# Input projections dealt anew between two attentions, and the second attention's outputs split pair by pair

**Profiler page.** How to read it: one execution, slowest core, us unless ns; L and a number is a source line. 1 busy time by engine, 2 the same in 40 slices (tenths; PEclk the granted TensorE clock), 3 DMA queues, 4 the chain that set the end, 5 groups by cost and what they waited for, 6 DMA issues and landing times.

```text
span 1698.4 us, 29872 instructions
## 1 busy us (share of the span) xinstructions
PE 1593.1 (94%) x11762; PEld 1472.4 (87%) x11762; DVE 969.3 (57%) x1764; ACT 686.5 (40%) x1296; POOL 630.1 (37%) x346
## 2 busy tenths in 40 slices
PE   6899998878999999999999999979799999999998
PEld 4788887666999999999987888857589999999998
DVE  6557756763666436616767667657456661663461
ACT  4334453454344324414444345535434441442342
POOL 4223231322744433343452323223255344334332
PEclk9899999988999999999999999989999999999999
DMA  6222220111323333333233232111222233323233
GB/s 186 79 81 83 64 57 26 45 45 39 98 77 88 88 87 88 88 87 88 75 92 103 68 95 54 42 32 45 65 63 78 85 88 88 88 86 88 87 87 94
DMA packets 242179, 131.43 MB, mean 77 GB/s; under 512 B 10303, under 2 KB 236591, under 8 KB 242039
## 3 DMA queue, kind: packets, MB, share of 16 engines
q1 hardware_dynamic: 242038, 129.52, 26.7%
HBM read 117.59 MB, written 11.62 MB: 76 GB/s over the span
## 4 chain that ended last, share of the span: by engine, by line
PE 68%; DVE 15%; ACT 6%; issue 3%; DVEq 3%; POOL 2%; ACTq 1%; DMA 0%; SPq 0%
PE g_ps L1154 13%; PE g_ps L1155 12%; PE g_ps L1158 12%; PE a_ps L1155 7%; PE a_ps L1154 7%; PE a_ps L1158 7%; DVE score L722 1%; ACT work L965 1%; PE a_ps L1245 1%; POOL w_lo L1671 1%; DVE a_ps L1647 1%; DVE top L719 1%; PE a_ps L676 1%; DVE score L1595 1%; DVE va L1465 1%
## 5 line engine op out<-in xcount | busy, mean ns | idle before, releaser
L1671 POOL TENSOR_TENSOR w_lo<-raw,w_hi 128x1024 fp32r<-128x1024 f32 (+2 forms) x210 | 503.5, 2398 | 724.2 <-ACT w_hi L872 724.2
L1154 PE MATMUL g_ps<-h_hi,w_hi 128*128 128x272 f32 (+1 forms) x1632 | 458.4, 298 | 16.8 <-DVEq L1554 11.9
L1155 PE MATMUL g_ps<-h_lo,w_hi 128*128 128x272 f32 (+1 forms) x1632 | 447.5, 292 | 0.0
L872 ACT ACTIVATE w_hi<-raw 128x1024 fp32r<-128x1024 f32 (+2 forms) x210 | 217.3, 1035 | 469.8 <-PE g_ps L1158 336.2
L1158 PE MATMUL g_ps<-h_hi,w_lo 128*128 128x272 f32 (+1 forms) x1632 | 342.6, 291 | 0.0
L1154 PEld LDWEIGHTS g_ps<-h_hi,w_hi 128*128 128x128 f32 (+1 forms) x1632 | 312.4, 191 | 26.9 <-DVEq L1554 14.1
L1155 PEld LDWEIGHTS g_ps<-h_lo,w_hi 128*128 128x128 f32 (+1 forms) x1632 | 312.0, 191 | 1.3 <-issue 0.5
L1158 PEld LDWEIGHTS g_ps<-h_hi,w_lo 128*128 128x128 f32 (+1 forms) x1632 | 259.2, 190 | 0.0
L1563 DVE SCALAR_TENSOR_TENSOR wts<-work,par,wts 128x546 f32<-128x546 f32 x176 | 201.7, 1146 | 99.3 <-ACT wts L1049 92.2
L1154 PE MATMUL a_ps<-h_hi,w_hi 128*128 128x272 f32 x704 | 190.4, 288 | 0.0
L1155 PE MATMUL a_ps<-h_lo,w_hi 128*128 128x272 f32 x704 | 190.1, 288 | 0.0
(11 more groups left out here) (233 smaller groups left out, 2796.9 us busy)
## 6 DMA issues: line engine op xcount, KB each, us to landing
raw<-in_w_up SPq DMA_DIRECT2D x88, 512.0 KB, 3.8
raw<-in_w_in SPq DMA_DIRECT2D x56, 512.0 KB, 3.8
raw<-in_w_down SPq DMA_DIRECT2D x32, 512.0 KB, 3.8
raw<-in_w_out SPq DMA_DIRECT2D x16, 512.0 KB, 3.8
raw<-in_w_down SPq DMA_DIRECT2D x16, 384.0 KB, 3.5
x_nat<-in_x_prompt SPq DMA_DIRECT2D x4, 512.0 KB, 5.9
strip<-bias_line SPq DMA_DIRECT2D x8, 256.0 KB
out_p_av<-v_nat SPq DMA_DIRECT2D x4, 512.0 KB, 5.5
```

The costliest lines, as they stand in the source:

```text
L872: act.activation(w_hi[:, n % SPLIT, 0:kt, 0:c], raw[:, n % RAW, 0:kt, 0:c], ACT.Copy).then_inc(hi_done, 1)
L1154: pe.matmul(g[0:c, a, 0:HALF], w_hi[:, s, j, 0:c], xh[:, mov], start=(j == 0), stop=False)
L1155: pe.matmul(g[0:c, a, 0:HALF], w_hi[:, s, j, 0:c], xl[:, mov], start=False, stop=False)
L1671: pool.tensor_tensor(w_lo[:, s, 0:kt, 0:c], raw[:, n % RAW, 0:kt, 0:c], w_hi[:, s, 0:kt, 0:c].bitcast(F32), ALU.subtract).then_inc(lo_done, 1)
```

**Old kernel.**

| | before |
|---|---|
| time, median of 3 runs | 1702.29 us (1701.92 to 1702.5) |
| profiled execution: time / span | 1700.19 us / 1698.4 us |
| mean granted TensorE clock | 0.979 of full |
| TensorE busy | 1593.1 us (94%) |
| VectorE busy | 969.3 us (57%) |
| ScalarE busy | 686.5 us (40%) |
| GpSimd busy | 630.1 us (37%) |
| DMA | 131.43 MB, mean 77 GB/s |
| chain that ended last | TensorE 68%, VectorE 15%, ScalarE 6% |

**Computes.**

```python
for l in range(2):
    h = rms_norm(x, norm1[l])
    a_q, a_k, a_v, b_q, b_k, b_v, i_q, i_k, i_w = split_cols(h @ w_in[l], PROJ_SPLITS)   # 8 heads of 64 in A and in B
    b_q, b_k = rms_norm(b_q, q_norm[l]), rms_norm(b_k, k_norm[l])                        # per head
    o_a = stick_breaking(a_q, a_k, a_v)              # z -> log-sigmoids, reversed cumsum over keys, exp, @ v
    o_b = indexed_sparse_attention(b_q, b_k, b_v, i_q, i_k, i_w, rel_bias)  # top-k keys by indexer, biased softmax, @ v
    x = x + concat(o_a, o_b) @ w_out[l]
    u = rms_norm(x, norm2[l]) @ w_up[l]              # then causal depthwise conv of width 3
    a, g = split(conv(u))
    x = x + (silu(g) * a) @ w_down[l]
```

**Modification.** In `a_phase`, the units bv 1 and bv 2 leave; bq 1 is finished there, the whole of bk 1 and the first half of bq 2 come in, and bq 0 moves up to heads 4 and 5, which keep two halves each instead of three. In `b_phase` the steps are written out one by one: bk 1 is normed in step 0, the keys of pairs 2 and 3 are written after steps 6 and 10 (before: after steps 7 and 11 had begun), bv 1 and bv 2 are projected here, steps 14 and 15 have no half, and the first halves of wo 0 and 1 go behind the last step. The prompt columns of an output tile of the second attention are split four steps later than its last logits, while other pairs run; only the 32 sample columns of these four tiles are left for the end (`OS`). For this the high halves get storage of their own over buffers that are idle then. The sample queries are copied by ScalarE (`QS`) instead of VectorE.

```diff
@@ -123,7 +123,7 @@
-    fill = [("aq", 1), ("ak", 1), ("aq", 2), ("ak", 2), ("aq", 3), ("ak", 3), ("bv", 0), ("bv", 1), ("bv", 2)]
+    fill = [("aq", 1), ("ak", 1), ("aq", 2), ("ak", 2), ("aq", 3), ("ak", 3), ("bv", 0), ("bq", 0)]
     halves = [half for u in fill for half in product(*u)]
     turn, leave = [("T", "av", PAIRS - 1), ("T", "ak", 0)], []
@@ -149,15 +149,17 @@
         s += [("AZ", h), ("AP", h)] + ([("AW", h // 2 - 1)] if h % 2 == 0 and h else []) + take() + take() + left() + [("TOPK", 1 + h % 2), ("AS", h)]
         s += (turned() if h % 2 == 0 else []) + [("AX", h)] + (turned() if h % 2 == 0 else [])
-        s += take() + (left() if h % 2 else [])
+        if h < 4:
+            s += take() + (left() if h % 2 else [])
         if h == NH - 3:
             s += turned()
     assert not halves and not leave
-    bq, bk, bq1 = product("bq", 0), product("bk", 0), product("bq", 1)
-    s += [("AZ", 6), ("AP", 6), ("AW", 2)] + turn + [bq[0], bq[1], ("E", "bq", 0), ("S", "bq", 0), ("AS", 6), ("AX", 6)]
-    s += [("N", "bq", 0), ("Y", "bq", 0), bk[0], ("M", "bq", 0), ("W", "bq", 0), ("AZ", 7), ("AP", 7), bk[1], bq1[0]]
-    s += [("E", "bk", 0), ("S", "bk", 0), ("TOPK", 1), ("AS", 7), ("AX", 7), ("N", "bk", 0), ("Y", "bk", 0), ("TOPK", 1)]
-    s += [("ASZ",), ("AW", 3), bq1[1], ("ASP",), ("ASS",), ("M", "bk", 0), ("W", "bk", 0), ("E", "bq", 1), ("S", "bq", 1), product("bk", 1)[0], ("ASV",)]
+    bk, bq1, bk1, bq2 = product("bk", 0), product("bq", 1), product("bk", 1), product("bq", 2)
+    s += [("S", "bq", 0), ("AZ", 6), ("AP", 6), ("AW", 2)] + turn + [("N", "bq", 0), bk[0], ("Y", "bq", 0), ("M", "bq", 0)]
+    s += [("AS", 6), ("W", "bq", 0), ("AX", 6), bk[1], ("E", "bk", 0), ("S", "bk", 0)]
+    s += [("AZ", 7), ("AP", 7), bq1[0], ("N", "bk", 0), bq1[1], ("Y", "bk", 0), ("AS", 7), ("M", "bk", 0), ("AX", 7), ("W", "bk", 0), ("TOPK", 1)]
+    s += [("E", "bq", 1), ("S", "bq", 1), ("TOPK", 1), bk1[0], ("ASZ",), ("AW", 3), ("N", "bq", 1), bk1[1], ("Y", "bq", 1), ("ASP",)]
+    s += [("M", "bq", 1), ("W", "bq", 1), ("ASS",), ("E", "bk", 1), ("S", "bk", 1), bq2[0], ("ASV",)]
     return s
@@ -166,47 +168,68 @@
     n = len(B_TILES) // 2
     first, half, after = ({j: [] for j in range(n + 1)} for _ in range(3))
-    for q in range(PAIRS - 1):
-        p, j = q + 1, QB * q
-        k = product("bk", p)
-        first[j] += [("N", "bq", p), ("BR", j), ("Y", "bq", p), ("M", "bq", p)]
-        half[j] += [k[0]] if q else []
-        after[j] += [("W", "bq", p)]
-        first[j + 1] += [("BR", j + 1)]
-        half[j + 1] += [k[1], ("E", "bk", p)]
-        after[j + 1] += [("S", "bk", p)]
-        first[j + 2] += [("N", "bk", p), ("BR", j + 2), ("Y", "bk", p), ("M", "bk", p)]
-        first[j + 3] += [("T", "bk", p - 1), ("BR", j + 3), ("W", "bk", p)]
-        if p < PAIRS - 1:
-            later = product("bq", p + 1)
-            half[j + 2] += [later[0]]
-            half[j + 3] += [later[1], ("E", "bq", p + 1)]
-            after[j + 3] += [("S", "bq", p + 1)]
-    last = QB * (PAIRS - 1)
-    value = product("bv", PAIRS - 1)
-    half[last - 1] += [value[0]]
-    half[last] += [value[1], ("E", "bv", PAIRS - 1)]
-    first[last] += [("T", "bk", PAIRS - 1)]
-    first[last + 1] += [("T", "bv", PAIRS - 1)]
-    half[last + 1] += [("G", "wo", 0, 0)]
-    half[last + 3] += [("G", "wo", 1, 0)]
-    for j in range(last, n):
-        first[j] += [("BR", j)]
+    def norm(j, *unit):
+        return [("N", *unit), ("BR", j), ("Y", *unit), ("M", *unit)]
+    bq2, bk2, bq3, bk3 = (product(kind, p) for p in (2, 3) for kind in ("bq", "bk"))
+    bv1, bv2, bv3 = (product("bv", p) for p in (1, 2, 3))
+    first[0] = norm(0, "bk", 1)
+    half[0] = [bq2[1]]
+    after[0] = [("W", "bk", 1), ("E", "bq", 2), ("S", "bq", 2)]
+    first[1] = [("T", "bk", 0), ("BR", 1)]
+    half[1] = [bv1[0]]
+    first[2] = norm(2, "bq", 2)
+    half[2] = [bv1[1], ("E", "bv", 1)]
+    first[3] = [("T", "bv", 1), ("BR", 3)]
+    half[3] = [bk2[0]]
+    after[3] = [("W", "bq", 2)]
+    first[4] = [("T", "bk", 1), ("BR", 4)]
+    half[4] = [bk2[1], ("E", "bk", 2)]
+    after[4] = [("S", "bk", 2)]
+    first[5] = [("BR", 5)]
+    half[5] = [bq3[0]]
+    first[6] = norm(6, "bk", 2)
+    half[6] = [bq3[1]]
+    after[6] = [("W", "bk", 2), ("E", "bq", 3), ("S", "bq", 3)]
+    half[7] = [bk3[0]] + norm(7, "bq", 3)
+    after[7] = [("W", "bq", 3)]
+    first[8] = [("BR", 8)]
+    half[8] = [bk3[1], ("E", "bk", 3)]
+    after[8] = [("S", "bk", 3)]
+    first[9] = [("T", "bk", 2), ("BR", 9)]
+    half[9] = [bv2[0]]
+    first[10] = norm(10, "bk", 3)
+    half[10] = [bv2[1], ("E", "bv", 2)]
+    after[10] = [("W", "bk", 3)]
+    first[11] = [("T", "bv", 2), ("BR", 11)]
+    first[12] = [("T", "bk", 3), ("BR", 12)]
+    half[12] = [bv3[0]]
+    first[13] = [("BR", 13)]
+    half[13] = [bv3[1], ("E", "bv", 3)]
+    first[14] = [("T", "bv", 3), ("BR", 14)]
+    first[15] = [("BR", 15)]
+    first[16] = [("BR", 16)]
+    half[n] = [("O", KT - 1), ("G", "wo", 0, 0)]
+    for p, j in enumerate((1, 2, 5, 9)):
+        after[j] += [("QS", p)]
     for j in range(9):
         after[j] += [("TOPK", 1)]
     for j in range(KT // 2):
         after[9 + j // 2] += [("O", j)]
+    for p in range(PAIRS - 1):
+        after[QB * p + 5] += [("O", PAIRS + p)]
     s = []
     for j in range(n + 1):
         if j < n:
             s += [("BL", j), ("BX", 2 * j), ("BX", 2 * j + 1)]
-        s += first[j] + half[j]
+        s += first[j] + (half[j] if j < n else [])
         if j >= 2 and B_TILES[2 * j - 4][1] == QB - 1:
             s += [("BV", (j - 2) // QB)]
         if j:
             s += [("BT", 2 * j - 2), ("BT", 2 * j - 1)]
         s += after[j]
-    s += [("BV", "s")]
+    s += half[n] + [("BV", "s"), ("OS",), ("G", "wo", 1, 0)]
     return s
@@ -230,7 +253,6 @@
     s += product("av", 3) + [("E", "av", 3), ("par",), ("TOPK", 1)]
     s += a_phase()
     s += b_phase()
-    s += [("O", j) for j in range(KT // 2, KT)]
     s += [("G", "wo", 0, 1), ("E", "wo", 0), ("X", 2, 0), ("G", "wo", 1, 1), ("E", "wo", 1), ("X", 2, 1)]
     for m in range(2, KT):
         s += product("wo", m) + [("E", "wo", m), ("X", 2, m)]
@@ -359,7 +381,11 @@
         ik_t = sb("ik_t", [P, TOK])
         iks_t = sb("iks_t", [P, KS])
         q_smp = sb("q_smp", [P, PAIRS, 2, DEC])
+        with ExitStack() as same:
+            o_high_k = same.enter_context(nc.sbuf_tensor("o_high_k", [P, 2, TOK], F32R))
         ks_t = {"a": sb("ksa_t", [P, PAIRS, KS]), "b": sb("ksb_t", [P, PAIRS, KS])}
+        with ExitStack() as same:
+            o_high_a = same.enter_context(nc.sbuf_tensor("o_high_a", [P, 2, TOK], F32R))
         vs_nat = {"a": sb("vsa", [P, SKB, NH * HD]), "b": sb("vsb", [P, SKB, NH * HD])}
         cache = sb("cache", [P, 2, NH * HD])
         excl = sb("excl", [P, WOFF[QB]], BF16)
...
@@ -552,6 +579,8 @@
         def rows_source(kind, p):
+            if kind == "bv" and p:
+                return o_t[:, KT - 1, :]
             if kind in ("av", "bv"):
                 return (nraw, vb)[p % 2][:]
             return k_t[:, k_slot(kind, p), :]
@@ -653,7 +682,12 @@
         def o_high(j):
-            return act_lo[:, (j + KT // 2) % KT, :]
+            if j < PAIRS:
+                return act_lo[:, j + PAIRS, :]
+            return (o_high_a, o_high_k)[(j - PAIRS) // 2][:, j % 2, :]
+        def o_cols(j):
+            return slice(0, TOK if j < PAIRS else SEQ)
         def f_place(f):
             part = 0
...
@@ -1026,14 +1060,23 @@
                         ins.then_inc(bt_out.sem, 1)
                 elif k == "O":
                     j = st[1]
-                    act.wait_ge(o_out.sem, o_out.at(l, ("a" if j < PAIRS else "b", "s")))
+                    act.wait_ge(o_out.sem, o_out.at(l, ("a", "s") if j < PAIRS else ("b", j - PAIRS)))
                     if j == 0:
                         act.wait_ge(tk_done.sem, tk_done.at(l, "s"))
-                    if j == PAIRS:
-                        act.wait_ge(v_out.sem, v_out.at(l, "b"))
-                    act.activation(o_high(j), o_t[:, j, :], ACT.Copy).then_inc(o_hi.sem, 1)
+                    act.activation(o_high(j)[:, o_cols(j)], o_t[:, j, o_cols(j)], ACT.Copy).then_inc(o_hi.sem, 1)
+                elif k == "QS":
+                    pair = st[1]
+                    act.wait_ge(r_done.sem, r_done.at(l, ("bq", pair)))
+                    act.wait_ge(o_full.sem, o_full.at(l, ("a", "s")))
+                    for e in range(2):
+                        r = slice(e * HD, (e + 1) * HD)
+                        act.activation(q_smp[r, pair, e, :], q_t[r, q_slot("bq", pair), SEQ:TOK], ACT.Copy)
+                elif k == "OS":
+                    act.wait_ge(o_out.sem, o_out.at(l, ("b", "s")))
+                    act.wait_ge(v_out.sem, v_out.at(l, "b"))
+                    act.activation(o_high_a[:, :, SEQ:TOK], o_t[:, PAIRS:PAIRS + 2, SEQ:TOK], ACT.Copy)
```

(30 more changed lines are left out.)

**Outcome.** Slower: a run takes 2.6% more time than it did.

The changed kernel takes 1746.41 us (median of 4 runs, 1743.84 to 1750.28) against 1702.39 us before (here the median of four runs too): the ratio is 1.0256, with a 95% interval from 1.0239 to 1.0274. It is 44 us slower.

A forecast was written before the change was run, and what follows sets the result against it. TensorE was taken to bound most of the span, but not where the change acts, where its idle time counts. Gains of 11 + 5 + 2 less 4 us made 14 us; forecast 1687 us, range 1670 to 1702 us.

The forecast's parts named there:

- The sum 11 + 5 + 2 - 4 us: Gains from normed keys, from split outputs and squares, and from refilled steps, less the loss at heads 4 and 5: 14 us.
- the projections are the same in all, so what counts is where TensorE idles: Around the second attention, unchanged projection work leaves TensorE's idle time to decide; it was busy 15.25 to 16.46 of 20 us.
- heads without a half behind their exponentials: First attention, heads 4 and 5: losing a half that covered 3.0 us costs 1 us each, 4 us in both layers.
- Keys a step sooner: Second attention: keys written a step or more ahead recover some 11 of 13.3 us that logits waited for normed keys.
- Split outputs and squares: The output product's 4.3 us wait for split outputs and 3.5 us of waits for squares should give about 5 us.
- Bare last steps: Second attention: filling steps 0 and 10, against steps 14 and 15 losing halves, gains 2 us, wo 0's first half included.
- way to the other side: Last steps cost 19 us, bare heads 12, waits removed 18: 13 us slower, 1715 us; slower by over 0.2%: chance 0.13.

**Why the prediction was wrong.**

It forecast 1687 us, faster (its sum of 14 us gained gives 1688 us); the kernel takes 1746 us. It weighed the waits that the change strikes at and was right about most of them, and left out what the new deal makes TensorE wait for. The sum 11 + 5 + 2 - 4 us has no term for that, so it stood at nothing.

**The main cause: evacuations dealt behind norms.** The forecast's step "the projections are the same in all, so what counts is where TensorE idles" took a half of a projection as 3.0 us of filling that goes wherever it is put. But a projection also holds a pair of PSUM banks until VectorE has evacuated it, and what follows needs the evacuated data. The new deal put six evacuations per layer behind the norm of another unit on VectorE, which works its list in order and sits there until ScalarE has sent the power that the norm needs; in one place a round of the top-k stood between as well, and the evacuation came 10.5 us after the unit's last matmul. In the changed kernel projections then waited 42.7 us for banks (11.9 us before) and transpositions 31.1 us (under 5 us), and idle time of TensorE is 39.8 of the 50.1 us by which the profiled span grew. With those six evacuations ahead of the norms (and a second buffer for raw keys), the deal untouched, the kernel took 1724.58 us: of a ratio of 1.0256 to the kernel before 1.0117 was left, so about half of the loss is this. TensorE's idle time was then 113.6 us, 8 us above the kernel before; what was left of the loss was mostly its clock, with the same matmuls busy for 1610.4 us instead of 1593.1. Another choice of banks, by which a unit takes the pair that is released earlier, took away a similar part with 1730.52 us (some of it by luck of the clock: 9.6 of the 19.1 us between the two traced executions lie in a stretch whose waits are the same in both), and nothing on top of the early evacuations (1729.38 us for both): banks and late evacuations are one cause, and the banks are only where part of it shows.

**The second cause: heads without a half behind their exponentials.** Heads 4 and 5 of the first attention lost the half of a projection between their exponentials and the next logits. The forecast gave them 4 us in both layers, 1 us each. By the trace the waits alone are 7.0 us; with only these halves moved in the kernel before, it took 1718.62 us, a ratio of 1.0076, some 13 us. The term was mis-sized about three times, because it held only the bare wait and not the clock behind it: around those heads the granted clock fell from 1.00 to 0.89 in layer 0. That the clock makes up the rest is read from the trace of one execution.

**Keys a step sooner, 11 us.** The mechanism was right: the 13.3 us in which logits waited for normed keys are gone. But the work that brings keys sooner is VectorE's, in the same steps as the evacuations, and what was saved there came back as waits for evacuations; with these moved ahead, logits waited 44.7 us for exponentials instead of 16.7, because the maxima stand behind the same work. With the norms spread so that no step had an evacuation and a norm, that wait fell to 26.4 us, but the time, 1719.14 us, shows no gain beyond noise.

**Split outputs and squares, 5 us.** The output product's wait for split outputs, 4.3 us, and the waits for squares, 3.5 us, are gone in the changed kernel's trace. The split alone, in the kernel before, left 3.1 of the 4.3 us, and measures as no change (1703.77 against 1704.18 us, ratio 0.9999, 0.9986 to 1.0011).

**Bare last steps, 2 us of gain in all.** The forecast set the filling of two early steps of the second attention against last steps that lose their half of a projection. Neither gain nor loss came: the waits of the second attention's logits for exponentials are 16.7 us, and 4.0 us for the samples' logits, against 20.2 us. The forecast counted step 14 among those that lose a half, but the list before gave it none; only step 15 lost one. Its way to the other side, 1715 us, put 19 us of loss into these steps, and that is not where it was; the 12 us that it put into the bare heads are about what these cost.

What stays open: early evacuations and spread norms together leave a ratio of 1.0094 (1.0064 to 1.0124), about what the bare heads cost by themselves (1.0076). That the two would add up to the whole was not tried, nor the new deal with those heads filled again.

**What to carry to other kernels.**

Before dealing matmuls into gaps, follow each unit to the end: which banks it holds, which engine empties them, and what stands ahead of that instruction on an engine that works in order. An instruction that waits for a third engine (here the norm behind ScalarE's power) belongs behind the evacuations, not ahead of them; where both share a buffer, as raw queries and keys do here, that takes a second buffer. And price a bare spot on TensorE by what the clock does after it, not by the wait alone.

**What the runs showed of the hardware.**

The same instructions at two clocks: up to the last head's logits the first attention has the same instructions in the changed kernel and in the run with other banks, with the same waits of 2.0 and 1.5 us behind the bare heads. Here is one stretch of layer 0 in the changed kernel and then with other banks. The columns are the window in us and its length; busy us and instructions of TensorE's matmuls, its weight loads, VectorE, ScalarE and GpSimd; the granted clock; the DMA share and GB/s.

```profile
210.00:250.00 40.00, 36.45 (x220) 30.04 (x219) 25.40 (x52) 20.93 (x41) 11.37 (x8) 0.87 0.13 34
```

```profile
210.00:250.00 40.00, 36.47 (x248) 30.96 (x248) 27.19 (x56) 23.51 (x45) 13.09 (x9) 1.00 0.12 34
```

With TensorE busy for the same 36.5 us the clock was 0.87 once and 1.00 once (a mean over its two levels, 1.2 and 2.4 GHz). From the first head's logits to the last head's it took 119.3 and 114.5 us: the clock after a short bare spot can fall or not, and here it was worth 4.8 us in a layer. The chip is not what decides, since one execution shows both. With other banks and early evacuations together it was 114.6 us in layer 0 and 119.1 us in layer 1:

```profile
L1304 PE MATMUL a_ps<-q_t,k_t x64: 269/429/693, 135.3 to 249.9; 64*128 64x512 f32 x16, 64*128 64x384 f32 x16, 64*128 64x256 f32 x16, 64*128 64x128 f32 x16
```

```profile
L1304 PE MATMUL a_ps<-q_t,k_t x64: 269/482/742, 972.1 to 1091.2; 64*128 64x512 f32 x16, 64*128 64x384 f32 x16, 64*128 64x256 f32 x16, 64*128 64x128 f32 x16
```

Single executions therefore differ for reasons that no edit made. The two layers took 119.3 and 119.1 us in the changed kernel and with early evacuations, 114.5 and 114.3 us with other banks, and 114.6 and 114.3 us with the norms spread. So 9.6 us of the 19.1 us between the traced spans of the changed kernel and of the run with other banks lie in this stretch, where the edit changes no wait; and so do 9.5 us of the 11.6 us between early evacuations alone and with the norms spread.

VectorE's instructions can grow beside GpSimd's. The last multiplication of the norms' Newton step, before and after (ns min, median, max; first and last start us), over layer 0 up to 700 us:

```profile
L1470 DVE SCALAR_TENSOR_TENSOR vb<-va,vb x8: 724/726/726, 254.7 to 368.6; 128x544 f32<-128x544 f32 x8
```

```profile
L1513 DVE SCALAR_TENSOR_TENSOR vb<-va,vb x8: 724/726/2804, 247.3 to 391.8; 128x544 f32<-128x544 f32 x8
```

In the changed kernel five of the eight took 0.73 us and three 2.7 to 2.8 us; each of the three began 0.1 to 0.6 us after GpSimd had begun to split a unit's weights. In the run with early evacuations this befell another instruction of the Newton step with two inputs; here it is on VectorE, and then GpSimd's subtraction beside it:

```profile
295.97 2.75 DVE L1513 TENSOR_TENSOR va<-va,vb 128x544 f32<-128x544 f32 x1
```

```profile
295.42 2.71 POOL L1720 TENSOR_TENSOR w_lo<-raw,w_hi 128x1024 fp32r<-128x1024 f32 x1 [2.08 <-ACT w_hi L911]
```

It took 2.75 us instead of 0.73, and began while GpSimd split a unit's weights. The Trainium skill, GPSIMD Engine Reference, section Specifications, says that GpSimd shares its SBUF interfaces with VectorE and contends with VectorE's instructions that have two SBUF inputs; the trace agrees. VectorE's busy time over the span, 969.3 us before, was 982.2 us after and 969.5 us with the norms spread. The three long multiplications, three in layer 1 too, make 12 us of the growth: the deal moved norms into the time of GpSimd's splits.
